# Two blocks with two mixtures of experts on one core: the second block's 32 experts in an order set by token count, and the scatter between two up slots

## The chip, the core and the metric

One core of a Trainium2 chip runs the whole program. The time is the device time of one execution in microseconds (us); the lower the better. TensorE (PE) multiplies, VectorE (DVE) and ScalarE (ACT) work on its results, SyncE (SP) issues nearly all the transfers from HBM.

## The reference, cut to what matters

Two transformer blocks of 256 tokens and width 1024 follow one another, each with attention, a mixer and a mixture of experts. The change lies in the second mixture. Each token goes to 4 of 32 experts; each expert has its own weights, and the reference adds up the weighted outputs of the experts in any order that suits it:

```python
def expert_block(args):
    rows, e = args
    xb = xt[rows]
    hb = xb @ w1[e] + b1[e]              # 1024 -> 2048
    g, u = hb[:, :D_EXPERT], hb[:, D_EXPERT:]
    g = jnp.minimum(g, SWIGLU_LIMIT)
    u = jnp.clip(u, -SWIGLU_LIMIT, SWIGLU_LIMIT)
    glu = g * jax.nn.sigmoid(g * SWIGLU_ALPHA)
    return ((u + 1.0) * glu) @ w2[e] + b2[e]   # 1024 -> 1024
```

All is float32. One expert's weights are 12 MB.

## The kernel before, in words

Everything up to the second experts is left as it is and told only as far as the change touches it. The second experts are worked one after the other, expert 0 to expert 31. The word place is used below for the position in this order; before the change the expert at place e is expert e.

**Weights.** `ring` in SBUF holds six slots of 2 MB, exactly one expert: slots 0 to 3 are the four quarters of w1 (the up slots), slots 4 and 5 the two halves of w2 (the down slots). SP issues the load of a slot of place e+1 (`expert2` in SP's block, L634) once PE has counted that slot of place e as used (the semaphore `products_done`, PD in the code). So the transfers run ahead of PE by at most one expert. SP also loads the expert's bias (L644).

**Sizes.** How many tokens an expert has is known only at run time. `ranks` puts a class per expert into the table `sizes`: at most 32, 64, 96 or 128 tokens, or more. Each engine loads the class of the current place into a register (`size_of`, L460) and branches. I call an expert 32-, 64-, 96- or 128-wide. For a 32-wide one four matmuls share the PE array's columns, for a 64-wide one two; a 96-wide one does both the 32- and the 64-wide instructions; its down slots are those of a 128-wide one. The code of all classes is written out for four places, and PE's loop runs over it eight times.

**One place on PE** (`expert2` in PE's block, L2503): the four up slots into PSUM pairs 0 and 1 (`ps[0]`, `ps[1]`), L2293 for 32 and 64, L2303 and L2309 for 128; `scatter2` (L2450), which spreads the outputs of the place before back over the 256 tokens into pairs 2 and 3; `gather2` (L2422), which collects the rows of the next place's tokens into pair 1; the turning of the hidden rows (L2339, L2344, L2348); the two down slots (L2393, L2379, L2384) into pair 2; and last the turning of the next pick matrix (`turn_picks2`, L2471), the last matmuls of a place.

**On DVE** per place: `picks` (L1525) makes the matrix that picks the next place's tokens, by comparing slot numbers with a column of `rank`; `hidden2` clips the two halves of the up product out of PSUM (L1780, L1783; after that it raises `up_free`, for which PE waits ahead of `gather2`, as pair 1 is written there), and makes the hidden rows (L1789, L1794); `add_outputs` (L1558) adds the four scattered pieces, weighted by a column of `comb`, to `ACC`. ACT copies the gathered rows (L871), the turned hidden rows, the down products to `YS` (L898) and the turned picks (L900).

**The end.** After place 31 a last scatter (L2542) follows, DVE adds it to the residual and normalizes (L1825 to L1843), and SP stores.

Of the kernel before, what the change touches and what calls it, by code (L numbers as in the profile page):

```python
# [30 lines left out]
def build(nc, a):  # L31
# [11 lines left out]
    with ctx:  # L43
# [60 lines left out]
        rank = sb("rank", NT * 33).rearrange("p (t e) -> p t e", t=NT)  # L104
# [338 lines left out]

        n_vec, n_small, n_p = 11, 20, 24
# [17 lines left out]
        def base_of(eng, e):  # L462

            return eng.value_load(bases[0:1, bass.ds(e, 1)], min_val=0, max_val=2 * T)

# [48 lines left out]
        def _(sp):  # L514
# [122 lines left out]
            b1e = a["exp_b1_2"][0].rearrange("e (q n) -> (e q) n", q=4)  # L637
            def pair2(i, wait_of, first=False):

                for k in range(12):  # L640
                    if k % 6 == 0 and not first:

                        sp.wait_ge(PD, wait_of(k))
                        sp.dma_start(b1q[0:97:32, k // 6], b1e[bass.ds(8 * i + 4 * (k // 6), 4), :])\  # L644
# [418 lines left out]
        def _(dve):  # L1063
# [387 lines left out]
            def ranks(n, step_name):  # L1451
# [6 lines left out]
                if n == NE2:  # L1458
                    over_96 = rank[0:1, 0, 0:n]
                    v.tensor_scalar(some, count, float(H4), -2.0, ALU.is_gt, ALU.mult)  # L1460
# [92 lines left out]
            def add_outputs(b, e, dst):  # L1553

                dve.wait_ge(sem(f"scattered{b}"), e + 1 if b == 2 else e)
                for t in range(NT):
                    for h in range(2):
                        ins = v.scalar_tensor_tensor(out=dst[:, t, 512 * h:512 * h + 512],  # L1558
                                                     in0=ps[2 + t][:, 512 * h:512 * h + 512],
                                                     scalar=comb0[:, t, bass.ds(e, 1)],  # L1560
                                                     in1=dst[:, t, 512 * h:512 * h + 512], op0=ALU.mult, op1=ALU.add)
# [7 lines left out]
            def pair_of_experts(i, first=False):  # L1569

                for k in range(2):
# [3 lines left out]
                    if k or not first:  # L1575
                        add_outputs(1, e, X)
# [17 lines left out]
            add_outputs(1, n1_exp, X)  # L1594
# [125 lines left out]
            routing_ahead(NE2, 1.0)  # L1720
            link(v.memset(ACC, 0.0))
# [30 lines left out]
            link(v.tensor_tensor(out=lg2, in0=lg2, in1=over(m16[:, :, 0:1], [P, NT, 32]), op=ALU.subtract), "route2_exp")  # L1752
            ranks(NE2, "rk2")
# [9 lines left out]
            dve.sem_inc(sem("outputs_added2"), 1)  # L1763

# [32 lines left out]
            def outputs_of_all(e):  # L1797

                dve.wait_ge(PD, 6 * e + (base_pd2 + 6))
                for t in range(NT):  # L1800
                    for h in range(2):
                        v.scalar_tensor_tensor(out=ACC[:, t, 512 * h:512 * h + 512], in0=ps[2 + t][:, 512 * h:512 * h + 512],
                                               scalar=comb0[:, t, bass.ds(e + 1, 1)],
# [3 lines left out]
            with looped(dve, 0, NE2 // 2) as i:  # L1807
                for k in range(2):
                    e = 2 * i + k
                    dve.wait_ge(PD, 6 * e + (base_pd2 + 1))  # L1810
                    picks(2, e + 1, 1 - k)

                    def body(w):
                        hidden2(e, w)
                        dve.wait_ge(sem("hidden_ready2"), e + 1)
                        add_outputs(2, e, ACC)
                        if w == T:
                            dve.wait_ge(sem("outputs_added2"), e + 2)
                            outputs_of_all(e)

                    by_class2(dve, size_of(dve, e), body)
# [7 lines left out]
            def last_rows(t):  # L1829

                dve.wait_ge(sem("last_scattered"), t + 1)
                for h in range(2):
                    c = slice(512 * h, 512 * h + 512)
                    link(v.scalar_tensor_tensor(out=ACC[:, t, c], in0=ps[2 + t][:, c], scalar=comb0[:, t, NE2:NE2 + 1],
# [18 lines left out]
        def _(pe):  # L1853
# [412 lines left out]
            def up_of_all(e, buf):  # L2266

                pe.wait_ge(sem("pickT_ready2"), e + 1)
                pe.wait_ge(sem("ys_ready2"), e + 1)
                pe.wait_ge(sem("outputs_added2"), e + 1)  # L2270
# [232 lines left out]
            def expert2(i, par, j, e, size):  # L2503
# [6 lines left out]
                scatter2(e)  # L2510
# [184 lines left out]
```

## Time and profile before

| | |
|---|---|
| time, median of 3 runs | 2121.69 us (2119.7 to 2127.8) |
| the profiled execution's own time | 2119.65 us |
| its span, first to last instruction | 2116.3 us (3.35 us lie around it) |
| mean granted TensorE clock | 0.953 of 2.4 GHz |
| PE matmuls busy | 1848.8 us, 87% of the span |
| HBM read | 616.57 MB |
| loads of the second experts' weights | 192 of 2048 KB |

Busy shares are means over the program. The second experts take the span from about 1064 us to the end, and what bounds them changes inside this stretch, so it is read stretch by stretch.

### The profile page before, as it was taken

Reading aid. Unit: us, or ns where it says so; the run is one execution under the profiler, and the core shown is the slowest. Engines: PE = TensorE matmul, PEld = TensorE weight load, DVE = VectorE, ACT = ScalarE, POOL = GpSimd, SP = SyncE. Lnnn points to the kernel's source line nnn. Section 1 sums busy time; section 2 is a strip of 40 time slices with the busy share of each in tenths; the row PEclk is TensorE's granted clock in tenths of the full one; section 3 lists DMA queues with packets and bytes.
Section 4 is the critical chain, followed back from the end, with each engine's and each line's share of the span. In section 5 each row is a group of like instructions: output and inputs, shape, how many; then the busy total and the mean of one; then the engine's idle time right before and its main releaser. Section 6 shows DMA issues by size and latency. Waiting matters only on the chain.

```text
span 2116.3 us, 27038 instructions
## 1 busy us (share of the span) xinstructions
PE 1848.8 (87%) x10025; PEld 961.5 (45%) x10026; DVE 577.2 (27%) x1144; ACT 399.6 (19%) x704; POOL 9.3 (0%) x25
## 2 busy tenths in 40 slices
PE   8999998898888999999787798989988877788886
PEld 6584546444446775554433333333343333233333
DVE  3373533222234024332411112122121212122213
ACT  1212202222211023430111111111111111011111
POOL 1000000000000000000000000000000000000000
PEclk9999998999999988999889999999998999999999
DMA  8754243999965371213479997799999999999990
GB/s 277 284 206 164 108 199 144 412 409 408 396 242 202 116 253 66 80 40 142 149 300 415 416 412 318 267 418 362 401 417 396 415 416 415 415 404 416 415 392 28
DMA packets 146977, 620.81 MB, mean 293 GB/s; under 512 B 12397, under 2 KB 21292, under 8 KB 109912
## 3 DMA queue, kind: packets, MB, share of 16 engines
q1 hardware_dynamic: 146368, 616.90, 73.8%
q8 instruction: 187, 3.06, 0.6%
q10 hardware_dynamic: 408, 0.74, 0.1%
q14 instruction: 14, 0.11, 0.0%
HBM read 616.57 MB, written 1.05 MB: 292 GB/s over the span
## 4 chain that ended last, share of the span: by engine, by line
PE 76%; DMA 13%; issue 5%; DVE 3%; ACT 2%; DVEq 1%; ACTq 0%; SPq 0%
PE pairs L2293 13%; DMA ring<-exp_w 12%; PE pairs L1891 11%; PE pairs L1882 7%; PE pairs L2214 5%; PE pairs L2450 4%; PE pairs L2393 4%; PE pairs L2422 4%; PE pairs L1945 3%; PE pairs L2243 3%; PE pairs L2137 3%; PE pairs L2379 2%; PE pairs L2296 2%; PE pairs L2438 1%; PE pairs L1986 1%
## 5 line engine op out<-in xcount | busy, mean ns | idle before, releaser
L2293 PE MATMUL pairs<-ring,r_at 128*32 128x512 f32 (+1 forms) x2176 | 351.4, 641 | 99.9 <-issue 55.6
L2293 PEld LDWEIGHTS pairs<-ring,r_at 128*32 128x32 f32 (+1 forms) x2176 | 86.1, 122 | 257.2 <-issue 251.4
L1891 PE MATMUL pairs<-ring,x_T 128*128 128x512 f32 (+1 forms) x416 | 160.4, 543 | 1.9 <-ACT x_T L949 1.3
L1882 PE MATMUL pairs<-x_T,ring 128*128 128x256 f32 x656 | 148.2, 388 | 6.4 <-DVEq L1075 5.7
L2393 PE MATMUL pairs<-ring,r_big 128*32 128x512 f32 (+1 forms) x896 | 123.0, 595 | 32.2 <-issue 32.2
L2450 PE MATMUL pairs<-r_at,r_big 128*128 128x512 f32 x256 | 129.1, 651 | 18.5 <-issue 18.4
L1882 PEld LDWEIGHTS pairs<-x_T,ring 128*128 128x128 f32 x656 | 127.2, 195 | 26.0 <-DVEq L1075 6.3
L1525 DVE TENSOR_SCALAR r_big<-r_u,rank 128x128 f32 x66 | 15.9, 284 | 436.6 <-PE pairs L2261 374.7
L2422 PEld LDWEIGHTS pairs<-r_big,r_mix 128*128 128x128 f32 x1056 | 125.4, 195 | 18.3 <-issue 18.3
L2422 PE MATMUL pairs<-r_big,r_mix 128*128 128x128 f32 x1056 | 125.7, 278 | 2.6 <-DVE r_big L1525 2.6
L2214 PE MATMUL pairs<-ring,r_at 128*64 128x256 f32 x1024 | 116.9, 381 | 0.0
L1780 DVE TENSOR_SCALAR r_big<-pairs 64x512 f32<-64x512 f32 (+2 forms) x35 | 24.2, 700 | 322.2 <-PE pairs L2261 300.4
L1891 PEld LDWEIGHTS pairs<-ring,x_T 128*128 128x128 f32 x416 | 74.6, 198 | 82.6 <-issue 80.3
L1050 ACT ACTIVATE r_big<-r_big 64x512 f32<-64x512 f32 (+2 forms) x35 | 22.1, 640 | 463.9 <-DVE r_big L1780 463.9
L1558 DVE SCALAR_TENSOR_TENSOR r_big<-pairs,combine,r_big 128x512 f32<-128x512 f32 x128 | 87.2, 744 | 54.9 <-PE pairs L2450 54.3
L2214 PEld LDWEIGHTS pairs<-ring,r_at 128*64 128x64 f32 x1024 | 73.9, 137 | 50.6 <-issue 19.6
L2450 PEld LDWEIGHTS pairs<-r_at,r_big 128*128 128x128 f32 x256 | 50.0, 205 | 73.2 <-issue 72.5
L2393 PEld LDWEIGHTS pairs<-ring,r_big 128*32 128x32 f32 (+1 forms) x896 | 39.7, 115 | 93.1 <-issue 91.4
L871 ACT COPY r_at<-pairs 128x1024 f32<-128x1024 f32 x33 | 33.4, 1013 | 221.7 <-PE pairs L2422 221.7
L2243 PE MATMUL pairs<-ring,r_big 128*64 128x512 f32 x256 | 60.2, 613 | 10.2 <-ACT r_big L876 10.2
L898 ACT COPY r_at<-pairs 128x1024 f32<-128x1024 f32 x32 | 32.4, 1012 | 193.9 <-PE pairs L2393 132.7
L1945 PE MATMUL pairs<-ring,x_T 128*128 128x512 f32 x128 | 64.8, 625 | 3.5 <-ACT r_big L743 3.5
(412 smaller groups left out, 1834.5 us busy)
## 6 DMA issues: line engine op xcount, KB each, us to landing
ring<-exp_w SPq DMA_DIRECT2D x192, 2048.0 KB, 20.0
ring<-w_in SPq DMA_DIRECT2D x23, 2048.0 KB, 8.3
ring<-w_gate SPq DMA_DIRECT2D x16, 2048.0 KB, 11.9
ring<-w_up SPq DMA_DIRECT2D x16, 2048.0 KB, 11.6
ring<-w_down SPq DMA_DIRECT2D x16, 2048.0 KB, 10.5
ring<-mod_w SPq DMA_DIRECT2D x12, 2048.0 KB, 18.0
ring<-w_out SPq DMA_DIRECT2D x4, 2048.0 KB, 8.2
ring<-w_branch SPq DMA_DIRECT2D x3, 2048.0 KB, 11.4
```

What stands on the lines that cost most here:

```text
L1558: ins = v.scalar_tensor_tensor(out=dst[:, t, 512 * h:512 * h + 512], in0=ps[2 + t][:, 512 * h:512 * h + 512], scalar=comb0[:, t, bass.ds(e ...
L1882: ins = mm(out[:, ct], w[:, k, c0 + P * ct:c0 + P * ct + P], xT[:, k], start=(k == 0), stop=(k == nk - 1))
L1891: ins = mm(out[:, t, 0:n], xT[:, k, P * t:P * t + P], w[:, k, c0:c0 + n], start=(k == 0), stop=(k == nk - 1 and bias is None))
L1945: mm(o, XT[:, k, P * t:P * t + P], w[:, k], start=(k == 0), stop=False)
L2137: ins = mm(o[:, 0:512], xT[:, k, P * t:P * t + P], w[:, k], start=(k == 0), stop=(k == KD - 1))
L2214: ins = mm(out, stat(k), w_[:, k, c0:c0 + n], start=(k == 0), stop=(k == KD - 1))
L2243: ins = mm(ps[2][H2 * h:H2 * h + H2, 0:512], HTF[:, at:at + H2], cols, start=beg, stop=end)
L2293: mm(out, stat(k), w_[:, k % 2, 512 * q:512 * q + 512], start=(k == 0), stop=False)
L2296: mm(out, ones[32 * q:32 * q + 1, 0:rows], b1q[32 * q:32 * q + 1, buf], start=False, stop=True)
L2393: ins = mm(ps[2][w * x:w * x + w, 512 * o_:512 * o_ + 512], HTF[:, at:at + w], w_[:, f, 512 * o_:512 * o_ + 512], start=(half == 0 and f % ...
L2422: ins = mm(ps[1][:, P * k:P * k + P], HT[:, t, P * k:P * k + P], pick[:, buf, t], start=(t == 0), stop=(t == NT - 1))
L2450: ins = mm(ps[2 + t][:, 512 * h:512 * h + 512], pickT[:, P * t:P * t + P], YS[:, 512 * h:512 * h + 512], start=True, stop=True)
```

## The change

The order of the second experts is now worked out on the chip. Places 0 and 1 keep experts 0 and 1, since their weights are loaded before the routing is known. The other 30 are sorted by token count; the ten with the most tokens stand at places 3, 6, 9, ..., 30 in falling order, the other twenty, in falling order too, at places 2, 4, 5, 7, 8, ..., 29, 31. So the expert with the fewest tokens is last. Tables hold for each place the class (`sizes`, rewritten) and the column (`column_of`), and every use of the expert's number becomes a load from `column_of`: the addresses of the weights and the bias on SP, the columns of `rank` and `comb` on DVE.

In PE's block the scatter moves from behind the fourth up slot to between the second and the third. On DVE `picks` now waits for that scatter (before: for the first up slot), and `add_outputs` stands ahead of `hidden2` (before: behind it).

```diff
+            def expert_at(p):
+                return sp.value_load(column_of[0:1, bass.ds(p + 1, 1)], min_val=1, max_val=NE2) - 1
...
                 for k in range(12):
+                    if k % 6 == 0:
+                        e = k // 6 if first else expert_at(2 * i + k // 6)
...
-                    expert2((j + k) % RING, k % 6, 2 * i + k // 6, wait_of(k))
+                    expert2((j + k) % RING, k % 6, e, wait_of(k))
...
+            sp.wait_ge(sem("experts_ordered"), 1)
...
-            def picks(b, e, buf):
+            def picks(b, e, buf, after=None):
 
                 slots = iota if b == 1 else slots_of[:, bass.ds(size_of(dve, e) * P, P)]
+                at = e + 1 if b == 1 else column(dve, e + 1)
+                if after is not None:
+                    dve.wait_ge(sem("scattered2"), after)
                 for t in range(NT):
-                    ins = v.tensor_scalar(pick[:, buf, t], slots, rank[:, t, bass.ds(e, 1)], None, ALU.is_equal)
+                    ins = v.tensor_scalar(pick[:, buf, t], slots, rank0[:, t, bass.ds(at, 1)], None, ALU.is_equal)
...
+            def experts_ordered():
+                for r in range(4):
+                    c = slice(8 * r, 8 * r + 8)
+                    src = keys[r % 2]
+                    link(v.max(out=by_count[:, c], in_=src))
+                    link(v.max_index(out=expert_by_count[:, c], in_max=by_count[:, c], in_values=src))
+                    if r < 3:
+                        link(v.match_replace(out=keys[1 - r % 2], in_to_replace=by_count[:, c], in_values=src,
+                                             imm_value=-1.0))
...
+                for table, c in ((sizes, 0), (column_of, 1)):
+                    v.tensor_copy(table[0:1, 4:32:3], class_and_column[:, c, 2:12])
+                    v.tensor_copy(table[0:1, 3:31:3], class_and_column[:, c, 12:32:2])
+                    ins = v.tensor_copy(table[0:1, 5:33:3], class_and_column[:, c, 13:32:2])
+                link(ins, "experts_ordered")
...
                     e = 2 * i + k
-                    dve.wait_ge(PD, 6 * e + (base_pd2 + 1))
-                    picks(2, e + 1, 1 - k)
+                    picks(2, e + 1, 1 - k, after=e + 1)
 
                     def body(w):
                         hidden2(e, w)
-                        dve.wait_ge(sem("hidden_ready2"), e + 1)
-                        add_outputs(2, e, ACC)
                         if w == T:
...
+                    column_before, own_column = column(dve, e), column(dve, e + 1)
+                    add_outputs(2, e, ACC, column_before)
                     by_class2(dve, size_of(dve, e), body)
...
+                at = column(dve, NE2)
...
                 for n in range(4):
                     up_slot(j, n, i, size, e, buf)
-                scatter2(e)
+                    if n == 1:
+                        scatter2(e)
                 pe.wait_ge(up_free, e + 1)
                 gather2(e + 1, 1 - buf)
```

How this moves instructions is seen at two places. The first is PE's program for one place, behind the fourth up slot, before the change (L2279 belongs to the branch for more than 128 tokens, L2450 is the scatter, L2422 the gather):

```order
L2279 MATMUL pairs<-r_big,ones 128x512 x8
L2331 UNCONDITIONAL_BRANCH [waits up_psum_free]
L2450 MATMUL pairs<-r_at,r_big 128x512 [waits pickT_ready2,ys_ready2]
L2450 MATMUL pairs<-r_at,r_big 128x512 x3
L2419 REGISTER_ALU [waits up_psum_free]
L2422 MATMUL pairs<-r_big,r_mix 128x128 [waits picked2]
L2422 MATMUL pairs<-r_big,r_mix 128x128 x15
L2337 COMPARE_AND_BRANCH [waits hidden_ready2]
```

The same place in the program of the change (its line numbers differ; L2485 is the gather):

```order
L2342 MATMUL pairs<-r_big,ones 128x512 x8
L2394 UNCONDITIONAL_BRANCH [waits up_psum_free]
L2482 REGISTER_ALU [waits up_psum_free]
L2485 MATMUL pairs<-r_big,r_mix 128x128 [waits picked2]
L2485 MATMUL pairs<-r_big,r_mix 128x128 x15
L2400 COMPARE_AND_BRANCH [waits hidden_ready2]
```

The four matmuls of the scatter no longer stand between the last up product and the wait for `up_psum_free` (the semaphore `up_free`). The second place is DVE's program for one place. Before the change, from the second of the two picks on, in the branch of a 32-wide expert:

```order
L1525 TENSOR_SCALAR r_big<-r_u,rank 128x128
L460 TENSOR_LOAD sizes
L460 ISA x2
L485 COMPARE_AND_BRANCH
L1767 REGISTER_ALU
L1780 TENSOR_SCALAR r_big<-pairs 64x512 [waits products_done]
L1783 TENSOR_SCALAR r_big<-pairs 64x512
L1789 SCALAR_TENSOR_TENSOR r_big<-r_big 64x512 [waits up_psum_free,gate_limited]
L1794 TENSOR_TENSOR r_big<-r_big 64x512 [waits sig_ready,up_times_gate]
L1558 REGISTER_ALU [waits scattered2,hidden_ready2]
```

And in the change, from the picks to the adding of the outputs (L1550 are the picks, L478 with `lambda_b` the loads of columns, L1583 the adding):

```order
L1550 ISA [waits scattered2]
L1550 TENSOR_SCALAR r_big<-r_u,rank 128x128
L1550 ISA
L1550 TENSOR_SCALAR r_big<-r_u,rank 128x128
L478 ISA
L478 TENSOR_LOAD lambda_b
L478 ISA x3
L478 TENSOR_LOAD lambda_b
L478 ISA x2
L1583 ISA [waits scattered2]
L1583 SCALAR_TENSOR_TENSOR r_big<-pairs,combine,r_big 128x512 x2
L1583 ISA
```

Picks, two more loads and the adding now stand behind the scatter and ahead of the clipping of the up product.

## Rows read from the trace of the kernel before

**Rows 1.** The page's 40 slices: the transfers' rate.
```profile
GB/s 277 284 206 164 108 199 144 412 409 408 396 242 202 116 253 66 80 40 142 149 300 415 416 412 318 267 418 362 401 417 396 415 416 415 415 404 416 415 392 28
```

**Rows 2.** Busy time by stretch; the last three numbers: clock, DMA share, GB/s.
```profile
1206.00:1636.00 430.00, 387.18 (x2234) 161.25 (x2230) 80.21 (x136) 61.22 (x82) 0.00 (x0) 0.97 0.93 374
1636.00:2068.00 432.00, 346.81 (x2219) 147.99 (x2220) 81.80 (x138) 62.61 (x83) 0.00 (x0) 0.94 1.00 408
2068.00:2116.30 48.30, 31.73 (x104) 16.07 (x102) 20.79 (x22) 9.82 (x19) 0.00 (x0) 0.90 0.06 22
```

**Rows 3.** Chain that ended last, from 1640 us: start, length, what.
```profile
2001.17 25.15 DMA ring<-exp_w
...
2043.74 7.12 PE pairs L2303 x16
```

**Rows 4.** PE groups by shape, second experts: count, then busy time, mean ns.
```profile
L2293 PE MATMUL pairs<-ring,r_at 128*32 128x512 f32 x1600 | 212.4, 646 | 78.4 <-issue 40.2 <-DMA ring<-exp_w 38.2
L2293 PE MATMUL pairs<-ring,r_at 128*64 128x512 f32 x576 | 139.6, 629 | 21.5 <-issue 15.4 <-DMA ring<-exp_w 3.6 <-ACT r_big L900 2.3
...
L2303 PE MATMUL pairs<-ring,r_at 128*128 128x512 f32 x16 | 7.1, 598 | 1.6 <-ACT r_big L900 1.6
```

**Rows 5.** PE's timeline: ends of places (L2471: 4, 5, ...), starts after long waits.
```profile
1206.17 0.44 PE L2471 MATMUL pairs<-ident,r_big 128*128 128x128 f32 x2
1209.12 3.57 PE L2293 MATMUL pairs<-ring,r_at 128*64 128x512 f32 x8 [2.51 <-issue]
...
1242.93 0.44 PE L2471 MATMUL pairs<-ident,r_big 128*128 128x128 f32 x2
...
1291.82 0.38 PE L2471 MATMUL pairs<-ident,r_big 128*128 128x128 f32 x2
...
1313.44 0.44 PE L2471 MATMUL pairs<-ident,r_big 128*128 128x128 f32 x2
1320.69 1.94 PE L2293 MATMUL pairs<-ring,r_at 128*32 128x512 f32 x8 [6.81 <-issue]
...
1371.50 0.38 PE L2471 MATMUL pairs<-ident,r_big 128*128 128x128 f32 x2
...
1396.58 0.44 PE L2471 MATMUL pairs<-ident,r_big 128*128 128x128 f32 x2
...
1624.14 0.44 PE L2471 MATMUL pairs<-ident,r_big 128*128 128x128 f32 x2
...
2041.73 0.44 PE L2471 MATMUL pairs<-ident,r_big 128*128 128x128 f32 x2
...
2097.97 0.38 PE L2471 MATMUL pairs<-ident,r_big 128*128 128x128 f32 x2
```

**Rows 6.** PE's timeline at place 5: last up matmul, scatter, gather.
```profile
1226.45 0.18 PE L2261 MATMUL pairs<-ones 1*1 1x1 f32 x2
1226.57 3.70 PE L2450 MATMUL pairs<-r_at,r_big 128*128 128x512 f32 x8
1230.11 3.73 PE L2422 MATMUL pairs<-r_big,r_mix 128*128 128x128 f32 x32
```

**Rows 7.** DVE's timeline: the clipping at places 5, 6 and 31.
```profile
1226.68 0.69 DVE L1780 TENSOR_SCALAR r_big<-pairs 128x512 f32<-128x512 f32 x1 [10.76 <-PE pairs L2261]
1227.29 0.68 DVE L1783 TENSOR_SCALAR r_big<-pairs 128x512 f32<-128x512 f32 x1
...
1267.62 1.28 DVE L1780 TENSOR_SCALAR r_big<-pairs 128x512 f32<-128x512 f32 x2 [17.20 <-PE pairs L2261]
1268.83 1.38 DVE L1783 TENSOR_SCALAR r_big<-pairs 128x512 f32<-128x512 f32 x2
...
2074.01 1.23 DVE L1780 TENSOR_SCALAR r_big<-pairs 128x1024 f32<-128x1024 f32 x1 [21.75 <-PE pairs L2314]
2075.15 1.22 DVE L1783 TENSOR_SCALAR r_big<-pairs 128x1024 f32<-128x1024 f32 x1
```

**Rows 8.** DVE: loads to a register (min/median/max ns), and the adding of outputs.
```profile
L460 DVEq FUSED_REGOPS  x113: 57/190/216, 359.3 to 2052.3; - x113
L460 DVEq TENSOR_LOAD <-sizes x81: 299/311/546, 358.7 to 2051.9; - x81
...
L1558 DVE SCALAR_TENSOR_TENSOR r_big<-pairs,combine,r_big 128x512 f32<-128x512 f32 x128 | 87.2, 744 | 54.9 <-PE pairs L2450 54.3
```

More of the change, by code:

```diff
@@ L103, in build @@
         comb = comb0[:, :, 1:33]
-        rank = sb("rank", NT * 33).rearrange("p (t e) -> p t e", t=NT)
+        rank0 = sb("rank", NT * 34).rearrange("p (t e) -> p t e", t=NT)
+        rank = rank0[:, :, 1:34]
         sizes = sb("sizes", 34, mybir.dt.int32)
@@ L441, in build @@
         slot_in_piece = base1[:, 68:84].rearrange("p (j c) -> p j c", j=4)
+        I32 = mybir.dt.int32
+        column_of = lamv[0:1, 0:34].bitcast(I32)
+        keys = [lamv[0:1, 40:72], lamv[0:1, 72:104]]
+        by_count = lamv[0:1, 104:136]
+        expert_by_count = lamv[0:1, 136:168].bitcast(U32)
+        class_and_column = lamv[0:1, 168:232].rearrange("p (c e) -> p c e", c=2)
+        key_first = sub_g[0:1, 0:32]
+        fixed_key = sub_g[0:1, 32:34]
         n_vec, n_small, n_p = 11, 20, 24
@@ L464, in base_of, with column @@
             return eng.value_load(bases[0:1, bass.ds(e, 1)], min_val=0, max_val=2 * T)
+        def column(eng, e):
+            return eng.value_load(column_of[0:1, bass.ds(e, 1)], min_val=0, max_val=NE2)
         def looped(eng, start, end):
@@ L1459, in ranks @@
                     over_96 = rank[0:1, 0, 0:n]
+                    v.scalar_tensor_tensor(out=keys[0], in0=count, scalar=32.0, in1=key_first, op0=ALU.mult, op1=ALU.add)
                     v.tensor_scalar(some, count, float(H4), -2.0, ALU.is_gt, ALU.mult)
@@ L1575, in pair_of_experts @@
                     if k or not first:
-                        add_outputs(1, e, X)
+                        add_outputs(1, e, X, e)
                         dve.wait_ge(sem("outputs_added1"), e)
@@ L1593, in _ @@
                 pair_of_experts(i)
-            add_outputs(1, n1_exp, X)
+            add_outputs(1, n1_exp, X, n1_exp)
             dve.wait_ge(sem("outputs_added1"), n1_exp)
@@ L1720, in _ @@
             routing_ahead(NE2, 1.0)
+            link(v.memset(rank0[:, :, 0:1], -1.0))
+            link(v.tensor_copy(key_first, io32[0:1]))
+            for e, key in enumerate((2.0 ** 21, 2.0 ** 20)):
+                link(v.memset(key_first[:, e:e + 1], key))
+                link(v.memset(fixed_key[:, e:e + 1], key))
+            for c in range(3):
+                link(v.memset(column_of[:, c:c + 1], c))
+            link(v.memset(column_of[:, 33:34], 0))
             link(v.memset(ACC, 0.0))
@@ L1752, in _, with more_than @@
             link(v.tensor_tensor(out=lg2, in0=lg2, in1=over(m16[:, :, 0:1], [P, NT, 32]), op=ALU.subtract), "route2_exp")
+            def experts_ordered():
[7 more added lines that the diff above has]
+                                             imm_value=-1.0))
+                link(v.tensor_tensor(out=by_count[:, 0:2], in0=by_count[:, 0:2], in1=fixed_key, op=ALU.subtract))
+                some, over_96 = keys[0], keys[1]
+                def more_than(n):
+                    return 32.0 * n + 31.5
+                v.tensor_scalar(some, by_count, more_than(H4), -2.0, ALU.is_gt, ALU.mult)
+                link(v.tensor_scalar(over_96, by_count, more_than(S96), 2.0, ALU.is_gt, ALU.mult))
+                v.scalar_tensor_tensor(out=some, in0=by_count, scalar=more_than(H2), in1=some, op0=ALU.is_gt, op1=ALU.add)
+                link(v.scalar_tensor_tensor(out=over_96, in0=by_count, scalar=more_than(P), in1=over_96, op0=ALU.is_gt,
+                                            op1=ALU.add))
+                link(v.tensor_copy(class_and_column[:, 1], expert_by_count))
+                v.tensor_tensor(out=class_and_column[:, 0], in0=over_96, in1=some, op=ALU.subtract)
+                link(v.tensor_scalar(class_and_column[:, 1], class_and_column[:, 1], 1.0, None, ALU.add))
+                for table, c in ((sizes, 0), (column_of, 1)):
[3 more added lines that the diff above has]
+                link(ins, "experts_ordered")
             ranks(NE2, "rk2")
@@ L1763, in _ @@
             dve.sem_inc(sem("outputs_added2"), 1)
+            experts_ordered()
             def hidden2(e, w):
@@ L1795, in hidden2, with outputs_of_all @@
                 ins.then_inc(sem("hidden_ready2"), 1)
-            def outputs_of_all(e):
+            def outputs_of_all(e, at):
                 dve.wait_ge(PD, 6 * e + (base_pd2 + 6))
@@ L1831, in last_rows @@
                 dve.wait_ge(sem("last_scattered"), t + 1)
+                at = column(dve, NE2)
                 for h in range(2):
                     c = slice(512 * h, 512 * h + 512)
-                    link(v.scalar_tensor_tensor(out=ACC[:, t, c], in0=ps[2 + t][:, c], scalar=comb0[:, t, NE2:NE2 + 1],
+                    link(v.scalar_tensor_tensor(out=ACC[:, t, c], in0=ps[2 + t][:, c], scalar=comb0[:, t, bass.ds(at, 1)],
                                                 in1=G2[:, c], op0=ALU.mult, op1=ALU.mult))
```

16 lines of the change are left out of this document (7 added, 9 removed).

## The prediction

> **What bounds the kernel now.** I read the page's slices first, for the rate of the transfers: from slice 21 to slice 39 it lies near 410 GB/s, with a dip (318, 267, 362) in the middle, and the last slice has 28 [rows 1]. So for most of the second experts HBM is the bound, and there are two stretches in which it is not. The windows size both: 374 GB/s over 430 us around the dip, 408 where nothing holds the transfers, and 22 in the last 48.3 us [rows 2]. The chain that ended last agrees: until 2043 us it goes through a transfer of weights, from then on through PE [rows 3]. At 408 GB/s the 6 x 2048 KB of an expert take 12.58 MB / 408 = **30.84 us**: that is the beat of the transfers.
>
> Next, what PE needs for an expert. The counts of PE's groups give the classes: 64 matmuls of a shape per expert, so 1600 = 25 x 64 with 32 columns and 576 = 9 x 64 with 64; the 96-wide do both, and the timeline's long places are 6, 8 and 11; so 22 experts are 32-wide, 6 are 64-wide, 3 are 96-wide and one, at place 31, is 128-wide [rows 4]. The ends of places give the times where PE had its weights ahead [rows 5]: 21.6 us for a 32-wide (place 7, 1291.82 to 1313.44), 25.1 for one at the second of the four unrolled places (place 9), 36.7 for a 64-wide (place 5), 48.9 for a 96-wide (place 6), 56.2 for the 128-wide (2041.73 to 2097.97). Place 8, a 96-wide at the head of PE's loop behind a 32-wide, took 58.1, with 6.81 us of issue ahead of it [rows 5]: I count a loop head behind a 32-wide expert as 58.1 - 48.9 = 9.2 us.
>
> So a 32-wide expert is some 9 us faster than its transfers and each large one 6 to 25 us slower. The ring holds one expert; how much lag it carries without a pause comes from the dip. Places 5 to 16 took PE 1624.14 - 1206.17 = 418.0 us [rows 5], 12 beats are 370.1; PE lost 47.9 us, the transfers 430 x (1 - 374/408) = 35.8 [rows 2]. **About 12.1 us** were carried.
>
> **The change, part by part.**
>
> *The last place.* Before, a 128-wide expert stood there: 48.3 us from the last weights (2068) to the end of the span [rows 2]. After, it is the smallest. Of a 21.6-us place what lies behind the landing of slot 3 is the place less three up slots (16 matmuls at 212.4/1600 = 0.133 us, 2.1 each [rows 4]) and less the scatter (3.7 [rows 6]), which now stands ahead, plus the new wait below (1.3): 21.6 - 6.4 - 3.7 + 1.3 = 12.8. Slot 3 lands two transfers, 2 x 30.84 / 6 = 10.3 us, before the last one. PE so ends about 3 us behind the last landing (nothing earlier fits: a down slot, 2.1, must follow it). From PE's end at 2098.35 [rows 5] to the end of the span (2116.3) it is 18.0 us; that chain gets two loads of a column on DVE. A load to a register and its two small operations are 311 + 2 x 190 ns [rows 8], so 1.0 to 1.4 for two; I take 1.2. New end: 3 + 18.0 + 1.2 = 22.2 instead of 48.3, **-26.1 us**.
>
> *The new wait.* Before, the scatter's 3.70 us lay between the last up product and the gather [rows 6], and DVE's clipping in them: at place 5 it ran from 1226.68 to 1227.97, 1.29 us; at the 96-wide place 6 it took 2.59, at the 128-wide 2.36 [rows 7]. The gather writes the PSUM pair that is being clipped and waits for the end of it. With the scatter gone from there, PE stands for that time, +1.3 (32- and 64-wide), +2.6, +2.4, and behind it in PE's queue stand the gather, the turning and both down slots. Between nothing (if the gather comes late anyhow) and 3.7 I take the clipping itself. Under the heading "Matmuls" the Trainium skill's page "Perfetto Trace Analysis" wants independent groups to rotate through PSUM banks, so that one is evacuated under the matmuls of the next; that speaks against the new place of the scatter. By it the sum is the same, as the rows of the clipping are what it costs; by a scatter whose place did not matter the sum would be some 17 us lower.
>
> *The order.* Where 64-wide ones stand every third place, PE needs 36.7 + 2 x 21.6 + 3 x 1.3 and, for three heads in twelve places, 7 = 91 us at most, for 92.5 of transfers: from place 15 on the transfers set the pace again. Places 3 to 12 hold the 128-wide and all three 96-wide. PE needs: 56.2 + 2.4 = 58.6; 2 x (48.9 + 2.6) = 103.0; place 12 at a loop head, 58.1 + 2.6 = 60.7; the 32-wide at 4, 7, 10 and 11, 4 x 22.9 = 91.6; at 5, where the issue gap may swallow the wait, 25.1; at 8, a head, 22.9 + 9.2 = 32.1; and 2.5 of issue at place 9, as at place 5 before [rows 5]. (The head at 4 follows the 128-wide; I count no wait there.) Together 373.6, ten beats are 308.4: 65.2 behind, less 12.1 carried, so the transfers pause 53.1 us. Before it was 35.8. **+17.3 us**. The new wait makes up 2.4 + 3 x 2.6 + 5 x 1.3 = 16.7 of it; by itself the order pauses the transfers about as long as the one before.
>
> *DVE's order.* Picks, two loads and the adding now stand between the scatter and the clipping: picks some 0.5, loads 1.2, adding 87.2/32 = 2.7 [rows 8], together 4.4 us, under PE's up slots 2 and 3: (21.6 - 3.7 - 3.7)/6 = 2.4 each, 4.8. It fits with 0.4 to spare; in the larger classes easily. Cover gone, it costs what rival C says. Sooner picks gain nothing: they were ready anyhow.
>
> *The rest.* Sorting (some 25 small operations) runs on DVE before the first scatter, while SP needs the table only at expert 2's loads; at 0.2 to 0.3 us each that is about 7 us, covered by the 12 MB that are under way for experts 0 and 1. SP's loads of columns (0.3 us once an expert, against 5.1 between two transfers) are hidden. One load stands ahead of the first gather: **+0.7**. All of it at worst, were nothing hidden: +8.
>
> Sum on the profiled execution: 2119.65 - 26.1 + 17.3 + 0.7 = 2111.6; its time lies 2.0 below the median of the runs, which gives 2113.6. **I forecast 2114 us.** The term I am least sure of is the +17.3.
>
> **Rivals.** *B, each large expert pays alone.* If heads cost nothing behind queued work, two 32-wide ones give back 2 x (30.84 - 22.9) = 15.9, more than the 12.1 of the ring, so lag doesn't pile up: pauses are 58.6 - 30.8 - 12.1 = 15.7 for the 128-wide and 3 x (51.5 - 30.8 - 12.1) = 25.8, together 41.5, +5.7 instead of +17.3: 2102. If the new wait vanishes too, some 10 less: 2092. For it: 6.81 of issue was only seen behind a run of short work [rows 5]. Against: the same waits were there in the dip, with as little lead. The Trainium skill's "Perfetto Trace Analysis", section "Optimization Strategy", says that interleaving regimes whose most-contended engine differs may improve performance: by that rule this case would be the result; the dip of the trace before, where large and small did alternate at 5 to 9 and still lost 35.8 us, agrees only in part.
>
> *C, slower: DVE is late.* If the adding isn't covered, so that the clipping and with it the gather come later by d in each 32-wide place, it costs 6d in places 3 to 12 and, past the slack of 1.5 in each of six later triples, 6 x (2d - 1.5). At d = 2.3 (the adding's 2.7 less 0.4) that is 13.8 + 18.6 = 32: 2146. It decides against the change from 6d + 12d - 9 = 8, d = 0.9; half that d of 2.3 gives 2125. For it: the margin is only 0.4, and a load took up to 546 ns [rows 8]. Against: all four pieces of the adding take PSUM that the scatter finished long before.
>
> *D, the last place isn't small.* Then the end's 26 us stay: 2140. With 22 experts of 32 at most [rows 4] and a sort by count I give it next to nothing.
>
> **How the numbers follow.** The forecast's case 0.57, B 0.27, C 0.15, D 0.01. Alone, the likeliest case runs from 2104 (one head hidden) to 2123 (place 4's head paid too). B goes to 2092 and C beyond 2140; the range that leaves 2 in 10 out is 2096 to 2130. About 0.5%, 10.6 us, is what a measurement can tell from no change here, so faster means below 2111.1, slower above 2132.3. Below lie B and a quarter of the forecast's case: 0.41. Above lie D and the larger part of C: 0.11. Between: 0.48.
>
> **What the profile after would show.** That the last place is small: the last weights land near 2068 + 17.3 + 0.7 = 2086, and the end follows 22 us later. The new wait: PE idle ahead of each gather, ended by DVE's clipping, 1.3 us, in the large classes 2.4 to 2.6. The order: one dip in the rate from about 1150 to 1500 us, worth 53 us of pauses, and 408 GB/s behind it. DVE's order: the adding ends before the last up product; if the clipping waits for the adding instead, C. If the dip is 42 us or less and no issue gap stands at heads 8 and 12, B. I am wrong if the rate dips again behind place 15, or the last landing comes sooner than 2070.

## The result: 0.7% slower, and the profile after

The change takes **2135.76 us** (median of 15 runs, 2125.3 to 2147.7), the kernel before 2121.69; the ratio is 1.0068 (95% interval 1.0047 to 1.0088). I had forecast 2114 with a range of 2096 to 2130. In a later set of runs on another chip the same kernel stood at 1.0045 (1.0026 to 1.0064).

The profiled execution is one of the slower ones, 2145.21 us with a mean granted clock of 0.942, where that of before had 0.953; within the 15 runs the time goes with the clock, from 2125.29 at 0.951 to 2147.71 at 0.939. So I set a second profile of the same kernel beside it below (2135.8 us, 0.947).

The page's slices of the change, clock and rate:

```profile
PEclk9999998999999999999899999998899999999998
GB/s 273 281 215 171 85 220 170 397 395 398 382 234 203 132 242 40 79 46 190 92 377 408 280 414 306 400 235 412 213 417 415 414 415 405 414 396 416 416 413 180
```

Beside [rows 1] there is one long toothed dip (280, 306, 235, 213), one tooth for each of the four largest experts at places 3, 6, 9 and 12, and full rate behind it. The windows of the change, cut where weights landed (the last of place 2, of place 14, of place 31); the last three numbers are clock, DMA share and GB/s, as in [rows 2]:

```profile
1140.30:1589.40 449.10, 389.59 (x2135) 172.68 (x2134) 79.46 (x131) 58.20 (x78) 0.00 (x0) 0.92 0.85 337
1589.40:2113.70 524.30, 444.64 (x2722) 196.99 (x2723) 101.10 (x172) 77.54 (x102) 0.00 (x0) 0.94 1.00 409
2113.70:2143.00 29.30, 11.71 (x80) 6.40 (x78) 14.29 (x16) 8.13 (x18) 0.00 (x0) 0.77 0.10 37
```

The same of the kernel before, cut at the same places:

```profile
1136.20:1543.50 407.30, 356.65 (x2147) 148.36 (x2146) 78.08 (x133) 57.59 (x78) 0.00 (x0) 0.97 0.93 375
1543.50:2067.90 524.40, 427.91 (x2681) 182.72 (x2681) 97.24 (x165) 76.50 (x101) 0.00 (x0) 0.94 1.00 407
2067.90:2116.30 48.40, 31.83 (x105) 16.16 (x103) 20.79 (x22) 9.82 (x19) 0.00 (x0) 0.90 0.06 22
```

This gives an account that adds up. Twelve beats of 30.84 us are 370.1, so the transfers paused 449.1 - 370.1 = 79.0 us in the first window, before 37.2. In the second window both run at the transfers' pace. The end shrank from 48.4 to 29.3. With the start of the first window: +4.1 (start), +41.7 (pauses, 79.0 for 37.3 over all 29 experts), -19.1 (end), together +26.7 = 2143.0 - 2116.3.

Where the pauses come from is seen in one place. PE's timeline of the change around the gather of place 7 (start, length, what; in brackets the idle time ahead and what ended it), and DVE's beside it:

```profile
1327.14 1.06 PE L2359 MATMUL pairs<-r_big,ones 1*32 1x512 f32 x8
1328.03 0.19 PE L2326 MATMUL pairs<-ones 1*1 1x1 f32 x2
1329.84 5.46 PE L2485 MATMUL pairs<-r_big,r_mix 128*128 128x128 f32 x32 [1.62 <-DVE r_big L1848]
```

```profile
1325.15 2.73 DVE L1583 SCALAR_TENSOR_TENSOR r_big<-pairs,combine,r_big 128x512 f32<-128x512 f32 x4 [1.07 <-issue]
1328.29 0.68 DVE L1845 TENSOR_SCALAR r_big<-pairs 64x512 f32<-64x512 f32 x1 [0.41 <-PE pairs L2326]
1329.00 0.69 DVE L1848 TENSOR_SCALAR r_big<-pairs 64x512 f32<-64x512 f32 x1
```

PE's up product ends at 1328.22; the gather waits 1.62 us for the clipping, where I forecast 1.3. DVE is not late: its adding ends at 1327.88, and the clipping waited for PE. What I had not forecast is the second number: the gather takes 5.46 us, where [rows 6] has 3.73. The clock of these stretches in the change, and behind it that of the gather of place 7 before:

```profile
1328.20:1329.84 1.64, 0.02 (x3) 0.01 (x1) 1.41 (x3) 0.63 (x1) 0.00 (x0) 1.00 0.97 400
1329.84:1335.30 5.46, 5.46 (x33) 5.34 (x34) 1.33 (x2) 0.00 (x0) 0.00 (x0) 0.69 1.03 426
```

```profile
1304.60:1308.30 3.70, 3.70 (x34) 3.58 (x32) 2.73 (x4) 0.00 (x0) 0.00 (x0) 1.00 1.01 421
```

Behind the wait TensorE was granted 0.69 on the mean, that is the lower of its two levels for part of the gather; 5.46 x 0.69 = 3.77 us, so the clock is all of the difference. In this profile 20 of the 32 gathers behind the wait take 5.4 us or more. The waits of PE in the change:

```profile
PE pairs L2485 <- DVE r_big L1848: 55.9, 32, 2.8
PE pairs L2356 <- issue: 49.6, 20, 6.8
```

A new wait in each place, 55.9 us in all; before, no gather waited for the clipping.

### The profile page after: what moved, and what is told of

Same layout as the page of the kernel before. It is cut to its first block, busy times and chain, and to the rows that moved or that the text cites. A ratio compares the mean times of both kernels' runs of the same rounds, so it can differ in the third digit from the quotient of the medians.

```text
span 2143.0 us, 27502 instructions
## 1 busy us (share of the span) xinstructions
PE 1879.4 (88%) x10025; PEld 990.0 (46%) x10026; DVE 582.0 (27%) x1187; ACT 399.5 (19%) x704; POOL 9.2 (0%) x25
## 4 chain that ended last, share of the span: by engine, by line
PE 85%; issue 6%; DVE 6%; ACT 2%; DVEq 1%; DMA 0%; ACTq 0%
PE pairs L2356 16%; PE pairs L1956 10%; PE pairs L2485 8%; PE pairs L1947 7%; PE pairs L2456 6%; PE pairs L2513 5%; PE pairs L2279 5%; PE pairs L2308 3%; PE pairs L2010 3%; PE pairs L2202 3%; PE pairs L2442 2%; PE pairs L2359 2%; PE pairs L2051 1%; PE pairs L2501 1%; PE pairs L1994 1%
## 5 line engine op out<-in xcount | busy, mean ns | idle before, releaser
L2356 PE MATMUL pairs<-ring,r_at 128*32 128x512 f32 (+1 forms) x2176 | 344.5, 627 | 53.9 <-issue 49.6
L2485 PE MATMUL pairs<-r_big,r_mix 128*128 128x128 f32 x1056 | 165.4, 331 | 59.3 <-DVE r_big L1848 55.9
L1550 DVE TENSOR_SCALAR r_big<-r_u,rank 128x128 f32 x66 | 15.9, 284 | 733.4 <-PE pairs L2513 731.9
L2356 PEld LDWEIGHTS pairs<-ring,r_at 128*32 128x32 f32 (+1 forms) x2176 | 83.4, 120 | 231.9 <-issue 223.9
L2485 PEld LDWEIGHTS pairs<-r_big,r_mix 128*128 128x128 f32 x1056 | 159.3, 243 | 63.3 <-issue 63.3
L2513 PE MATMUL pairs<-r_at,r_big 128*128 128x512 f32 x256 | 118.4, 605 | 0.4 <-issue 0.4
L2279 PE MATMUL pairs<-ring,r_at 128*64 128x256 f32 x1024 | 116.9, 381 | 0.0
L2279 PEld LDWEIGHTS pairs<-ring,r_at 128*64 128x64 f32 x1024 | 73.9, 137 | 50.6 <-issue 19.7
L1583 DVE SCALAR_TENSOR_TENSOR r_big<-pairs,combine,r_big 128x512 f32<-128x512 f32 x128 | 87.2, 744 | 36.5 <-issue 36.5
L2308 PE MATMUL pairs<-ring,r_big 128*64 128x512 f32 x256 | 65.3, 656 | 10.2 <-ACT r_big L897 10.2
L919 ACT COPY r_at<-pairs 128x1024 f32<-128x1024 f32 x32 | 32.4, 1012 | 198.2 <-PE pairs L2456 132.6
L892 ACT COPY r_at<-pairs 128x1024 f32<-128x1024 f32 x33 | 33.4, 1012 | 177.4 <-PE pairs L2485 177.4
L1956 PE MATMUL pairs<-ring,r_big 128*128 128x512 f32 x144 | 63.1, 594 | 0.4 <-ACT r_big L1040 0.2
```

The source lines that it names most:

```text
L1956: ins = mm(out[:, t, 0:n], xT[:, k, P * t:P * t + P], w[:, k, c0:c0 + n], start=(k == 0), stop=(k == nk - 1 and bias is None))
L2279: ins = mm(out, stat(k), w_[:, k, c0:c0 + n], start=(k == 0), stop=(k == KD - 1))
L2308: ins = mm(ps[2][H2 * h:H2 * h + H2, 0:512], HTF[:, at:at + H2], cols, start=beg, stop=end)
L2356: mm(out, stat(k), w_[:, k % 2, 512 * q:512 * q + 512], start=(k == 0), stop=False)
L2485: ins = mm(ps[1][:, P * k:P * k + P], HT[:, t, P * k:P * k + P], pick[:, buf, t], start=(t == 0), stop=(t == NT - 1))
L2513: ins = mm(ps[2 + t][:, 512 * h:512 * h + 512], pickT[:, P * t:P * t + P], YS[:, 512 * h:512 * h + 512], start=True, stop=True)
```

## The experiments

All times are medians; ratios are to the kernel before, on the same chip. The table splits each profiled execution as above: start (when the last weights of place 2 landed), pauses (last landing less start less 29 x 30.84), end (from the last landing to the end of the span). The start lies ahead of what the edits touch and moves by several us between executions of one kernel.

| kernel | us | ratio (95%) | start | pauses | end |
|---|---|---|---|---|---|
| before | 2121.7 | 1 | 1136.2 | 37.3 | 48.4 |
| the change | 2135.8 | 1.0068 (1.0047 to 1.0088) | 1140.3 | 79.0 | 29.3 |
| the change again | 2133.4 | 1.0045 (1.0026 to 1.0064) | 1133.8 | 79.0 | 26.8 |
| order only | 2109.5 | 0.9935 (0.9912 to 0.9957) | 1134.2 | 55.5 | 23.7 |
| scatter only | 2151.2 | 1.0137 (1.0109 to 1.0165) | 1133.7 | 67.9 | 51.3 |
| scatter and fill | 2137.4 | 1.0072 (1.0043 to 1.0100) | 1128.8 | 60.4 | 52.1 |
| change and fill | 2129.4 | 1.0040 (1.0017 to 1.0063) | 1133.2 | 69.7 | 24.2 |
| change, gather in pair 3 | 2114.0 | 0.9977 (0.9955 to 0.9999) | 1143.9 | 58.9 | 22.9 |
| order only, largest last | 2123.3 | 1.0007 (0.9981 to 1.0033) | 1139.2 | 29.3 | 57.1 |
| spread | 2097.8 | 0.9882 (0.9857 to 0.9906) | 1137.8 | 35.8 | 26.3 |
| spread, change's scatter | 2114.4 | 0.9982 (0.9955 to 1.0008) | 1135.8 | 51.0 | 28.5 |
| spread, pair 3 | 2090.6 | 0.9856 (0.9822 to 0.9891) | 1132.0 | 33.9 | 23.8 |

**The order alone.** The change with its scatter, picks and adding put back (the part in PE's block):

```diff
-                    if n == 1:
-                        scatter2(e)
+                scatter2(e)
                 pe.wait_ge(up_free, e + 1)
```

> Edit: the new order and the smallest expert last, but scatter, picks and adding at their old places. Theory W (the wait): what made the change slower is PE's wait for the clipping ahead of the gather, 1.5 to 2.8 us in each place, and the granted clock that is lower in most gathers behind it (5.46 us instead of 3.73). Without both, a 32-wide expert takes 21.6 again, places 3 to 12 about 357 us, and the transfers pause some 36 us as in the kernel before; the last place saves about 26. Expected 2096 us (2090 to 2104), 1.2% below the kernel before. Theory O (the order): the large experts every third place pile up a lag that the ring can't carry, and the scatter is a minor part; then this stays at 2118 to 2136 us.

It measured 0.9935: the order is a gain of 11 us by the medians (14 by the ratio), not a loss, but only about half of what I expected. Its windows:

```profile
1134.20:1559.00 424.80, 376.32 (x2164) 160.44 (x2163) 82.67 (x136) 58.22 (x78) 0.00 (x0) 0.96 0.89 358
1559.00:2084.10 525.10, 435.94 (x2741) 186.06 (x2739) 101.77 (x172) 78.61 (x104) 0.00 (x0) 0.95 1.00 408
2084.10:2107.80 23.70, 7.68 (x42) 2.66 (x42) 13.25 (x14) 7.06 (x17) 0.00 (x0) 0.80 0.11 45
```

The end is near the forecast, 23.7 us. But the pauses are 424.8 - 370.1 = 54.7 us in the first window, where I had 36. PE took 374.9 us for places 3 to 12 and not 357, from the end of place 2 to the end of place 12:

```profile
1144.19 0.44 PE L2538 MATMUL pairs<-ident,r_big 128*128 128x128 f32 x2
...
1519.16 0.38 PE L2538 MATMUL pairs<-ident,r_big 128*128 128x128 f32 x2
```

The four large ones took 220.5 of it (forecast 214.6), the six 32-wide 154.4 (forecast 142). No wait of PE in these places ends on DVE, so the new loads of columns on DVE are not what costs here. PE's timeline of place 5 in this run shows what the 32-wide ones lose:

```profile
1227.62 1.45 PE L2360 MATMUL pairs<-ring,r_at 128*32 128x512 f32 x9 [1.30 <-issue]
...
1234.13 1.92 PE L2360 MATMUL pairs<-ring,r_at 128*32 128x512 f32 x16 [1.01 <-issue]
...
1240.04 6.11 PE L2517 MATMUL pairs<-r_at,r_big 128*128 128x512 f32 x8 [2.99 <-issue]
```

Three gaps of issue, that is of time in which PE waited for nothing that the profile shows, and a scatter of 6.11 us behind the last of them instead of 3.70, at a mean clock of 0.60. The kernel before has its 32-wide experts in such runs too, but mostly at places 17 to 23 and 28 to 30, where PE waits for weights in six of ten anyway (3.6 to 7.3 us) and a gap there costs little.

The large ones lose by the same two things. At place 6, 52.0 us here and 48.9 in [rows 5], the gap ahead of the down slots is about the same, and the twelve matmuls behind it are not; the order alone, and behind the dots the kernel before:

```profile
1289.99 8.46 PE L2446 MATMUL pairs<-ring,r_big 128*128 x12 [2.21 <-issue]
...
1277.98 5.41 PE L2379 MATMUL pairs<-ring,r_big 128*128 x12 [2.11 <-issue]
```

The mean clock of these twelve was 0.64 in the one and 1.00 in the other.

No run tests where the gaps come from, so that stays open. The trace has a hint: at place 5 the queue of instructions (q8 in the profile) started a block of 16 KB at 1225.12, 1231.42 and 1237.31, and the three gaps ended 2.5 to 2.7 us behind these starts. Over the second experts of this run 29 of the 32 gaps of more than 0.5 us ahead of up slots and scatters have such a start in them or at most 2.5 us ahead of them; of the 28 gaps of 1.0 to 1.5 us ahead of the 32- and 64-wide experts' down slots three have one. So PE may stand there for its own code.

**The scatter alone.** The order of before, with

```diff
                 for n in range(4):
                     up_slot(j, n, i, size, e, buf)
-                scatter2(e)
+                    if n == 1:
+                        scatter2(e)
```

and DVE's order as in the change.

> Edit: the order of the kernel before (expert 0 to 31), but scatter, picks and adding at the new places. Theory W: each gather waits 1.5 to 2.8 us and about six in ten then take 5.46 instead of 3.73; in places 5 to 16, where PE is behind, that is 12 x 1.9 + 7 x 1.7 = 35 us more of pauses, some more where 32-wide experts no longer catch up, 3 to 4 at the last place: 2160 us (2145 to 2172). Theory O: 2122 to 2130, a few us above the kernel before.

It measured 1.0137, some 29 us, within the range. The two halves of the change add up: 0.9935 x 1.0137 = 1.0071, for 1.0068 measured. The wait is the same in total:

```profile
PE pairs L2419 <- DVE r_big L1783: 55.8, 32, 2.8
```

**Is it the clock?** Two matmuls fill the wait:

```diff
+                pe.wait_ge(sem("outputs_added2"), e + 2)
+                with pe.If(size < 4):
+                    for h in range(2):
+                        mm(ps[3][:, 512 * h:512 * h + 512], pickT[:, 0:P], YS[:, 512 * h:512 * h + 512], start=True,
+                           stop=True)
                 pe.wait_ge(up_free, e + 1)
```

> Edit: the change, with two more matmuls of 128x512 (as two of the scatter's four) between the wait for the adding and the wait for the clipping; they write a PSUM pair whose contents are no longer needed, so nothing is computed differently. They fill the 1.6 us in which PE stands. Theory W with the clock as its larger part: the granted clock stays at 1.0 in the gathers, which take 3.73 to 3.83 us each; a 32-wide place falls from 25.0 to about 23.6, the pauses by 18 or more, the end by some 6: 2110 us (2103 to 2118). If the gather is slow for another reason (the work of DVE and ACT beside it, the PSUM pair), it stays at 5.46 us with the fill in front and the time at 2132 to 2140.

Place 7 of this run, and the clock of its gather:

```profile
1322.34 1.98 PE L2578 MATMUL pairs<-r_at,r_big 128*128 128x512 f32 x4
1324.16 3.73 PE L2485 MATMUL pairs<-r_big,r_mix 128*128 128x128 f32 x32
```

```profile
1324.15:1327.80 3.65, 3.65 (x33) 3.54 (x31) 1.23 (x2) 0.00 (x0) 0.00 (x0) 1.00 1.01 417
```

The mechanism is right: with work in place of the wait the gather is at 3.73 us and clock 1.00 again; in 26 of 32 places it takes 3.73 to 3.84, and the mean clock in it is 1.00 in 31 of them and 0.91 in one; the work of DVE and ACT beside it is the same. I had its size too large. The time fell to 1.0040, some 6 us (against 1.0068; against 1.0045 nothing that can be told); the pauses fell by 9.3. A part came back elsewhere: place 5, 27.0 us in the change, took 29.4 with gaps of issue that the wait had covered. The same edit on the scatter alone:

> Edit: the order of the kernel before, scatter, picks and adding at the new places, and the two filling matmuls ahead of the wait for the clipping. Theory W with the wait as its larger part: the gathers go back to 3.73 us, but the fill takes as long as the wait did, so a third of the scatter's 30 us comes back: 2141 us (2136 to 2146). With the clock as the larger part: 2125 to 2134. If the clock has no part: 2150 to 2158.

From 1.0137 to 1.0072, 13.8 us, within the first expectation. So the fill gives back some 14 of the scatter's 29 us in the one order, and in the other between 1 and 6 of 26, by which of the two sets of runs of the change it is set against; in the pauses, 7.5 and 9.3. What the clock by itself is worth the runs don't tell closer than that, as the fill takes 1.85 us itself, more than the wait.

**Is it the wait?** The gather goes where nothing is being clipped:

```diff
-                pe.wait_ge(up_free, e + 1)
+                pe.wait_ge(sem("outputs_added2"), e + 2)
                 gather2(e + 1, 1 - buf)
...
-                        ins = mm(ps[1][:, P * k:P * k + P], HT[:, t, P * k:P * k + P], pick[:, buf, t],
+                        ins = mm(ps[3][:, P * k:P * k + P], HT[:, t, P * k:P * k + P], pick[:, buf, t],
```

(and ACT copies the rows from pair 3).

> Edit: the change, with the gather written to PSUM pair 3 instead of pair 1, so that it waits for the adding (which ended 0.34 us before the last up product in the 32-wide places) and not for the clipping. Theory W: the idle ahead of the gather falls under 0.4 us, the gathers take 3.73, a 32-wide place 21.7: 2095 us (2088 to 2104). If the new order on DVE (loads and adding ahead of the clipping) or the order of the experts is the cause: 2118 to 2136.

It measured 0.9977, 19 us below the change, at 2114.0 where I expected 2095: most of the scatter's cost is gone, what the order costs is left. The order on DVE is still that of the change, so it is not what cost this time. PE's timeline at place 6 and, behind the dots, the gather of place 7:

```profile
1286.92 3.84 PE L2485 MATMUL pairs<-r_big,r_mix 128*128 128x128 f32 x32
1292.51 0.45 PE L2402 MATMUL pairs<-ident,r_big 64*128 64x64 f32 x4 [1.75 <-DVE r_big L1859]
...
1324.51 3.84 PE L2485 MATMUL pairs<-r_big,r_mix 128*128 128x128 f32 x32
```

No wait at this 32-wide; in six of the 32 places the gather now has a gap of issue of 1.6 to 1.8 us ahead of it. At the 96-wide the next wait shows itself, 1.75 us for the hidden rows, whose making the scatter used to cover. The large four took 231.9 us here and 220.5 with the scatter at its old place, the six 32-wide 151.4 and 154.4: the new place is no gain in this order.

**Where the gain of the last place went.** The order alone, with the 128-wide at the end again:

```diff
-                    v.tensor_copy(table[0:1, 4:32:3], class_and_column[:, c, 2:12])
+                    v.tensor_copy(table[0:1, 4:5], class_and_column[:, c, 31:32])
+                    v.tensor_copy(table[0:1, 7:32:3], class_and_column[:, c, 3:12])
...
+                    ins = v.tensor_copy(table[0:1, 32:33], class_and_column[:, c, 2:3])
```

> Edit: the order alone (scatter, picks and adding at their old places), but the 128-wide expert at place 31, where it was before, and the smallest at place 3. Theory L: a large expert costs for what it exceeds the transfers' beat by wherever it stands. Without it in the middle PE's lag over places 6 to 12 is 48.4 us, the pauses 36 instead of 54; at the end it brings the 48.3 + 1.2 us back instead of 23.7: 2118 us (2112 to 2123), 8 above the order alone. Rival: the last place by itself is worth the 25 us that the end shrinks by, and the rest of the order costs nothing: 2132 to 2138.

It measured 1.0007, 2123.3 us, just above the range of lag (to 2123) and 9 us below that of its rival (from 2132). The end is 57.1 us instead of 23.7, the pauses are 29.3 instead of 55.5:

```profile
1139.20:1538.80 399.60, 343.56 (x2168) 142.91 (x2167) 80.22 (x136) 57.14 (x78) 0.00 (x0) 0.95 0.94 380
...
2062.80:2119.90 57.10, 39.08 (x123) 19.03 (x121) 20.78 (x22) 9.83 (x19) 0.00 (x0) 0.91 0.05 19
```

So moving the 128-wide expert from the end to place 3 takes 33.4 us from the end and puts 26.2 into the pauses.

**A better order.** The four largest at 3, 11, 19 and 27, the 64-wide at 5, 7, 13, 15, 21 and 23, the scatter at its old place:

```diff
-                    v.tensor_copy(table[0:1, 4:32:3], class_and_column[:, c, 2:12])
+                    v.tensor_copy(table[0:1, 4:29:8], class_and_column[:, c, 2:6])
+                    v.tensor_copy(table[0:1, 8:25:8], class_and_column[:, c, 6:9])
+                    v.tensor_copy(table[0:1, 6:23:8], class_and_column[:, c, 9:12])
...
```

> Edit: scatter, picks and adding at their old places, smallest expert last, but the ten large ones spread over the whole program: the four largest at places 3, 11, 19 and 27, the 64-wide at 5, 7, 13, 15, 21 and 23. Theory L (lag): the ring carries some 12 us of PE's lag, and a large expert costs pauses for what it exceeds 30.84 us by beyond that, if PE has caught up ahead of it; with 57.6 and 52 us from the run with the order alone that is 14.7 + 3 x 9.1 = 42 us of pauses instead of 54: 2097 us (2092 to 2103), 12 below the order alone. Rival: the issue gaps of the short experts eat what PE would catch up, the pauses stay at 50 or more and the time at 2106 to 2112.

It measured 0.9882, 2097.8 us for 2097 expected: between two of the largest PE catches up. The pauses are 35.8, a little below the 42 expected. With the change's scatter in this order, and with the gather in pair 3 as well:

> Edit: the change with the ten large experts spread over the program (as in the run with the spread order), scatter, picks and adding at the change's places. Theory W: a 32-wide place takes 25 us again where PE is behind, so that PE catches up some 8 us between two of the four largest instead of 18, and each of these is longer by 2.5 to 4.5; about 60 us of pauses instead of 36 and an end longer by 3: 2125 us (2115 to 2132). Rival: spread like this, the wait lies in the slack that PE has against the transfers: 2098 to 2106.

> Edit: the run before it, with the gather in PSUM pair 3, so that it doesn't wait for the clipping. Theory W: most of the loss is gone; what stays is that in the large places the gather alone covers the making of the hidden rows, for which PE waited 1.75 us at place 6 of the run with pair 3: 2102 us (2097 to 2108), not below the spread order with the scatter at its old place. Rival: the scatter's new place gains something once the wait is gone (the last place ends 3.7 us sooner): 2088 to 2095.

The first measured 0.9982, just under its range: the scatter's place costs 17 us here and not 26 (21 and not 28 by the ratios), between the two expectations; that some of the waits fall where PE has slack fits this, and PE waits for weights ahead of the largest ones here too (0.8 to 1.5 us at places 10, 18 and 26). The second measured 0.9856, 2090.6 us, the best of all and in the range of its rival: once the gather doesn't wait, the scatter's new place costs nothing that these runs can tell. The windows of a first stretch (cut at 1558 us, not at a landing) and of the end:

```profile
1132.00:1558.00 426.00, 381.71 (x2143) 162.50 (x2132) 81.53 (x134) 60.25 (x78) 0.00 (x0) 0.96 0.96 390
...
2060.30:2084.10 23.80, 6.07 (x30) 2.09 (x26) 13.25 (x14) 6.84 (x16) 0.00 (x0) 0.71 0.11 45
```

The end is 23.8 us, for 26.3 with the old place; two profiles of the change alone differ by as much (29.3 and 26.8). That this version beats the spread order is not shown: their intervals overlap. That it beats the kernel before, by 1.4%, is.

The unedited change ran beside these four:

> The changed kernel itself, unedited, on the chip of the other three, so that they can be set against it: 2135 us (2130 to 2140), 0.7% above the kernel before. If its time belongs to the chip that it first ran on, it differs from that by more than 10 us.

It measured 1.0045, so the result doesn't hang on the chip. Its second profile has the same pauses:

```profile
1133.80:1580.20 446.40, 385.30 (x2139) 168.91 (x2137) 79.87 (x131) 58.23 (x78) 0.00 (x0) 0.94 0.85 340
1580.20:2107.20 527.00, 447.94 (x2745) 201.41 (x2746) 102.25 (x173) 77.60 (x103) 0.00 (x0) 0.94 1.00 407
2107.20:2134.00 26.80, 9.17 (x57) 3.85 (x56) 13.26 (x14) 8.13 (x18) 0.00 (x0) 0.81 0.11 42
```

## Why the prediction was wrong

I forecast 8 us faster on the profiled scale (-26.1 + 17.3 + 0.7); the profiles are 27 and 18 us slower. By the steps:

1. **What bounds the kernel, and the beat.** Right. Behind place 14 the weights of the last 17 experts take 524 to 527 us, 30.8 to 31.0 each, in the change, in the kernel before and with the order alone, and the change runs at 409 GB/s there, as I said.

2. **"By itself the order pauses the transfers about as long as the one before."** This failed first, by the run with the order alone: 55.5 us instead of 37.3. Without the wait my prices for places 3 to 12 come to 373.6 - 16.7 = 356.9 us; PE took 374.9. I priced four of the six 32-wide experts at the 21.6 us of place 7, the shortest in [rows 5]; they took 21.7 to 25.5, 5.7 more in all. Place 5 took 30.0 for 25.1 and place 8 32.4 for 30.8, the four large ones 5.9 more than their prices. The gaps of issue and the lower clock that cost this time are in the trace of before too, but not at each of the places that I took prices from. That is +18.2 of pauses where I had nothing. The rest of the sum held: 374.9 less 308.4 of transfers and 12.1 carried gives 54.4 for the 55.5 measured, and the 400.3 us of the change, from the end of place 2 to the end of place 12, give 79.8 for 79.0.

```profile
1149.66 0.44 PE L2534 MATMUL pairs<-ident,r_big 128*128 128x128 f32 x2
...
1549.98 0.38 PE L2534 MATMUL pairs<-ident,r_big 128*128 128x128 f32 x2
```

3. **"I take the clipping itself"** for the new wait. Also failed, by its size: the place and the releaser were right and the idle time nearly (1.62 us, 2.5 to 2.8 in the large places; 20.8 us over places 3 to 12 for the forecast 16.7), but the wait brings a lower granted clock into the gather behind it, which I had not priced: 18.0 us more in the ten gathers of places 3 to 12. That is 38.8 us, but these places are only 25.4 longer than with the order alone, mostly because 10.7 us of the gaps of issue are gone (30.8 for 41.5). The scatter's new place so added 23.5 us of pauses to those of the order alone, where I had 16.7. The bound of 3.7 us per place that I set above the clipping held for the 3.4 us that a 32-wide place lost (place 7, 21.6 to 25.0), but not at the four large ones, where wait and slower gather came to 4.3 to 5.7.

Terms 2 and 3 came to 17.3 in my sum and to 41.7 on the chip. My total for the pauses of the order with the wait, 53.1, is by accident about what the order alone gives.

4. **The last place.** Right in its mechanism, too good in its size: -19.1 and -21.6 in the two profiles, for -26.1. With the order alone it is -24.7. In the change PE is still 9 us behind the last landing, not 3 (and the way from PE's end to the end of the span is 20.2 us, for 19.2): triples of 25-us experts and a 64-wide take about as long as their transfers, so the lag of the dip is carried to the end. Moreover the gain was borrowed: the run with the largest last shows that the same expert costs 26 us of pauses at place 3.

5. **DVE's order.** Right: at place 7 the adding ended 0.34 us before the last up product, for a margin of 0.4. Rival C had the sign of the result but not its cause.

6. **Start-up, +0.7.** Not told apart: the start lay 4.1 us later in one profile and 2.4 sooner in the other.

Rival B, by which each large expert pays alone, fell for this order: the pauses were 79 us and not 42, and the heads of the loop still waited (5.7 and 6.1 us of issue at places 8 and 12). In the spread order its mechanism holds.

The Trainium skill's page "Perfetto Trace Analysis", section "Matmuls", wants independent groups to rotate through PSUM banks, so that one's evacuation lies under the next one's matmuls. The run with pair 3 agrees: another pair took the gather's wait for the clipping from 1.62 us to nothing and 19 us from the time.

The Trainium skill's page "Perfetto Trace Analysis", section "Optimization Strategy", says that interleaving regimes with different most-contended engines may improve performance. The runs agree where the stretch between two PE-bound experts is long enough to catch up: with the four largest at every third place the transfers paused 55.5 us, at every eighth 35.8.

## What to carry to other kernels

Price work that is moved away from in front of a wait by what it covered, and then add what the stall does to the instructions behind it: here waits of 1.5 to 2.8 us made the next 3.7 us of matmuls 1.7 longer or more in 20 of 32 places. Where a ring lets one side lag by a fixed time, what counts of an order is whether the slow items have enough fast ones between them to catch up, with the fast ones priced at what they take in a run of their kind and not at their best. And a shorter end need not be a gain of that size: ask where the long item's time goes instead.

## What the runs showed of the hardware

After idle of 1.5 to 2.8 us ahead of the gather the granted clock fell in some places and not in others. Of 32 gathers in the profile of the change 20 took 5.4 us or more, at a mean clock of 0.55 to 0.69, and twelve 3.83 at 1.00; ten of the twenty and eight of the twelve stood behind waits of the same 1.62 to 1.63 us. With the wait filled by matmuls 31 of 32 had a mean clock of 1.00. The same holds for gaps of issue: behind one of 2.21 us the next twelve matmuls took 8.46 us, behind one of 2.11 us 5.41. What decides between the two stays open.

The mean granted clock of whole executions of one kernel went from 0.939 to 0.951, and their times with it by 22 us: more than the whole effect of the change.
